# Placing the gathered rows of one expert table by a computed permutation, and reordering the work around it

## The chip, the cores and the metric

The kernel runs on the 8 cores of one Trainium2 chip. Each core has a matmul engine (PE, TensorE), VectorE (DVE), ScalarE (ACT), GpSimd (POOL), a queue engine (SP) and 16 DMA engines. The metric is the device time in microseconds of the slowest core. The cores share nothing but the inputs: each computes 32 of the 256 tokens.

## The reference

One layer of a streaming encoder: RMSNorm, a wide input projection, an mLSTM branch, a sliding-window attention branch, a gated merge, an output projection, and then the part that the change touches, a retrieval mixer over 16384 experts:

```python
q = (xt @ w_q).reshape(T, P_HEADS, 2, P_HALF)              # 8 heads
s = jnp.einsum('thcd,ckd->thck', q, sub_keys)              # 2 x 128 product keys
v1, i1 = lax.top_k(s[:, :, 0], P_TOPK)                     # 16
v2, i2 = lax.top_k(s[:, :, 1], P_TOPK)
best, pos = lax.top_k((v1[..., :, None] + v2[..., None, :]).reshape(T, P_HEADS, 256), P_TOPK)
e_idx = i1[pos // 16] * 128 + i2[pos % 16]                 # take_along_axis
g = jax.nn.softmax(best, axis=-1)
act = gelu(einsum('thkd,td->thk', expert_u[e_idx], xt))
out = einsum('thk,thkd->td', g * act, expert_v[e_idx])
```

A core thus needs 32 x 8 x 16 = 4096 row uses of `expert_u` and as many of `expert_v`; a row is 2048 float32, 8 KB.

## The kernel before

**The long first part** streams 41 blocks of weights (164 loads of 1 MB, SP's queue) through ScalarE and VectorE, which split each half unit into two parts (`hi_half`, `lo_half`), and PE (`products`). The change leaves it alone.

**The expert part** works in two passes, `a` = 0 and 1, of four heads each. Partition p holds head p // 32 of the pass and token p % 32; a pass has 16 columns k, the 16 experts of each such pair. GpSimd issues all gathers in the order of `gather_kind`: 16 columns "u" and 16 "v" of the first pass, 2 "list u", 16 "u" of the second, 8 "v", 2 "list v", 8 "v". There are `NB` = 13 buffers of 128 x 2048; gather m waits until gather m - 13 is used. A row index past the table moves no row, so a gather has up to 128 rows.

For "u", VectorE computes `dot(a, k)`, the product of the 128 gathered rows with the tokens. For "v", PE adds weight times row into PSUM bank 0 (`value`), whose weight matrix spreads partitions to tokens.

First pass: all 128 rows of "u" are loaded. For "v" each expert is loaded once: VectorE compares all names (`later_copies`), ScalarE counts (L807, `counted`), `choose` and `place` (a product on PE) put the kept names into `vidx`, `keep` (VectorE) hands them to GpSimd; the rows of column k are rotated by 8k partitions (`rotated(ident_twice, k)`, `LANES` = 8). The weights of the copies are merged with `merge` and `turn_merged` (PE) and `spread_out` (ScalarE).

Second pass: experts used twice or more go to a list of up to 256 rows, loaded once each for both tables. VectorE builds it with `hot`, `count_up`, `write_list` and PE with `table`, `offsets`, `row_of_each`, `list_out`; `listed` releases the two "list u" gathers. `find_listed(h)` then marks, eight columns at a time, which of the 16 x 128 uses are in the list (`listed_slot`); `alone` is the rest. The "u" and "v" gathers load only the alone rows, "u" in the partition of its use, "v" rotated by 8k as above (`place_all` on PE, `keep_all` on VectorE, `turn_weights`). `list_products` turns the list rows on PE, multiplies them with the tokens, and `look`, `add_looked` bring the results to their uses.

Each engine runs its list in a written order. PE: name_columns(0), places, place and merge of columns 0 to 7, turn_merged, values(0, 0), values(0, 1), table, offsets, row_of_each, list_out, merge(0, 2), merge(0, 3), turn_merged of both, values(0, 2), values(0, 3), name_columns(1), place_all, list_products, look, and the second pass's weights and values. VectorE: the 16 dots of the first pass with `choose`, `keep`, `weights(0, 0)` and `later_copies` between them, then routing(1), hot, weights(0, 1), count_up, write_list, find_listed, and the 16 dots of the second pass with mask_lists, keep_all, split_products, add_looked and weights between them. After the last value PE's bank is copied out (L1879) and stored.

Of the kernel before, what the change touches and what calls it, by code (L numbers as in the profile page):

```python
# [117 lines left out]
def block_program(nc, units, w_if, x_seq, x_near, x_own, norm2, consts_d, head_consts_d, small_d, subk_d,  # L118
                  expert_u, expert_v, out_d):
    with ExitStack() as ctx:  # L120
# [314 lines left out]
        def _(pool):  # L435
# [43 lines left out]
            for m, (kind, a, k) in enumerate(gather_kind):  # L479
                if kind == "u" and k % (TOP // 2) == 0:  # L480
                    if a == 0:
                        pool.wait_ge(idx_ready, k // (TOP // 2) + 1)
# [15 lines left out]
                if m >= NB:  # L498
                    before = gather_kind[m - NB][0]
                    if before == "u":  # L500
                        pool.wait_ge(dot_done, used_before(m - NB, "u"))
                    elif before == "list u":
                        pool.wait_ge(u_turned_mm, 4 * gather_kind[m - NB][2] + 4)
# [1487 lines left out]
```

## Time and profile before

| | |
|---|---|
| runs | 729.52, 714.28, 717.97 us; median 717.97 |
| profiled execution | 716.17 us, span of its slowest core 714.4 us (core 3) |
| spans of the cores | 702.4 to 714.4 us |
| HBM read, whole span | 245.97 MB, 345 GB/s |
| busy on core 3 | PE 591.0, DVE 593.9, ACT 450.0, POOL 121.1 us |

The profile is of one execution. Busy time counts the engine's own work, not its waits. The DMA share of a window is the mean busy share of the core's 16 DMA engines; GB/s is what they moved in it.

### The profile page before, as it was taken

The numbers are of one execution on the slowest core, as the hardware profiler recorded it, in microseconds if no ns is written. First come the engines' busy times: TensorE is split into PE (matmuls) and PEld (weight loads), VectorE is DVE, ScalarE is ACT, GpSimd is POOL, SyncE is SP. The second block draws the span as 40 slices with busy tenths as digits, with TensorE's granted clock in tenths as the row PEclk, the third lists the DMA queues.
The fourth block names the chain that finished last, engine by engine and source line by source line (L and its number), as shares of the span: only waits on it lengthen the run. The fifth ranks groups of instructions, "written<-read, shape, count | busy, mean of one in ns | idle before, by whom it ended". The sixth has DMA issues, their size and how long they took to land.

```text
span 714.4 us, 8602 instructions; the slowest of 8 cores (702.4 to 714.4 us)
## 1 busy us (share of the span) xinstructions
PE 591.0 (83%) x2916; PEld 413.3 (58%) x2916; DVE 593.9 (83%) x892; ACT 450.0 (63%) x621; POOL 121.1 (17%) x95
## 2 busy tenths in 40 slices
PE   2799999999979999999986998999849347498375
PEld 2667788888857766668964545433425333268331
DVE  4899787787798899989987988889889999857970
ACT  3787967766786788988976877777736841033000
POOL 1000000010010000000010000000046567166670
PEclk9999888888886999999997998999969657598578
DMA  8999999999999999999999999999999999799996
GB/s 279 343 300 342 344 347 327 312 290 301 328 294 304 310 336 340 333 347 326 349 334 350 335 339 336 344 347 337 340 340 339 345 338 327 251 316 339 332 327 231
DMA packets 34219, 232.21 MB, mean 325 GB/s; under 512 B 5757, under 2 KB 5773, under 8 KB 5973
## 3 DMA queue, kind: packets, MB, share of 16 engines
q1 hardware_dynamic: 24048, 174.34, 73.3%
q0 software_dynamic: 9968, 57.26, 23.8%
q8 instruction: 23, 0.38, 0.3%
q14 instruction: 20, 0.16, 0.1%
q10 hardware_dynamic: 160, 0.07, 0.1%
HBM read 245.97 MB, written 0.26 MB: 345 GB/s over the span
## 4 chain that ended last, share of the span: by engine, by line
PE 45%; DVE 23%; DMA 16%; issue 7%; ACT 6%; POOL 1%; POOLq 0%; DVEq 0%; SPq 0%; ACTq 0%
DMA raw<-in_units 12%; DVE wlo L1322 9%; PE PS L859 7%; PE PS L860 6%; PE PS L914 4%; PE PS L869 3%; PE PS L870 3%; PE PS L854 3%; PE PS L855 3%; PE PS L856 3%; ACT whi L535 3%; DMA gx<-in_expert_v,vidx 2%; DVE raw L1678 2%; PE PS L1045 2%; ACT same L807 2%
## 5 line engine op out<-in xcount | busy, mean ns | idle before, releaser
L1322 DVE TENSOR_TENSOR wlo<-raw,whi 128x1024 fp32r<-128x1024 f32 x328 | 387.2, 1225 | 47.2 <-PE PS L856 19.7
L535 ACT ACTIVATE whi<-raw 128x1024 fp32r<-128x1024 f32 x328 | 335.5, 1053 | 106.7 <-PE PS L856 32.4
L859 PE MATMUL PS<-whi,xt 128*128 128x512 f32 x288 | 128.1, 445 | 9.5 <-DVE wlo L1322 9.5
L860 PE MATMUL PS<-wlo,xt 128*128 128x512 f32 x288 | 121.6, 422 | 0.0
L859 PEld LDWEIGHTS PS<-whi,xt 128*128 128x128 f32 x288 | 60.4, 210 | 27.8 <-DVE wlo L1322 10.1
L860 PEld LDWEIGHTS PS<-wlo,xt 128*128 128x128 f32 x288 | 60.5, 210 | 9.7
L869 PE MATMUL PS<-whi,heads_t 128*64 128x512 f32 x128 | 57.5, 449 | 5.8 <-DVE wlo L1322 5.8
L870 PE MATMUL PS<-wlo,heads_t 128*64 128x512 f32 x128 | 53.7, 420 | 0.0
L914 PEld LDWEIGHTS PS<-const,ev 128*128 128x128 f32 (+1 forms) x272 | 37.6, 207 | 21.1 <-ACT ev L630 11.7
L914 PE MATMUL PS<-const,ev 64*128 64x32 f32 (+2 forms) x272 | 38.6, 287 | 12.0 <-ACT ev L630 8.7
L1678 DVE SCALAR_TENSOR_TENSOR raw<-raw,xw 128x2048 f32<-128x2048 f32 x17 | 38.4, 2289 | 5.1 <-DMA raw<-in_expert_u,eidx 4.7
L456 POOL TENSOR_TENSOR kt<-kt,sig 128x1024 f32<-128x1024 f32 x2 | 6.7, 3352 | 202.6 <-ACT sig L612 202.6
L869 PE MATMUL PS<-whi,xw_t 128*64 128x512 f32 x64 | 27.6, 432 | 12.5 <-DVE wlo L1322 12.0
L854 PE MATMUL PS<-whi,xt 128*128 128x512 f32 x80 | 34.8, 435 | 1.2 <-DVE wlo L1322 1.2
L856 PE MATMUL PS<-whi,xt 128*128 128x512 f32 x80 | 34.0, 425 | 0.0
L855 PE MATMUL PS<-wlo,xt 128*128 128x512 f32 x80 | 34.0, 425 | 0.0
L865 PE MATMUL PS<-whi,px 128*64 128x256 f32 x128 | 32.2, 291 | 0.1
L866 PE MATMUL PS<-wlo,px 128*64 128x256 f32 x128 | 31.7, 287 | 0.0
L869 PEld LDWEIGHTS PS<-whi,heads_t 128*64 128x64 f32 x128 | 18.6, 145 | 21.5 <-issue 12.0
L869 PE MATMUL PS<-whi,y_t 128*64 128x512 f32 x64 | 27.0, 422 | 2.4 <-DVE wlo L1322 2.3
L870 PE MATMUL PS<-wlo,xw_t 128*64 128x512 f32 x64 | 26.4, 413 | 0.0
L870 PE MATMUL PS<-wlo,y_t 128*64 128x512 f32 x64 | 26.0, 407 | 0.0
(374 smaller groups left out, 899.3 us busy)
## 6 DMA issues: line engine op xcount, KB each, us to landing
raw<-in_units SPq DMA_DIRECT2D x164, 1024.0 KB, 10.6
xs<-in_x_seq SPq DMA_DIRECT2D x2, 1024.0 KB, 7.9
raw<-in_expert_u,eidx POOLq DMA_INDIRECT x17
x<-in_x_own POOLq DMA_DIRECT2D x1, 256.0 KB, 7.6
out<-ev SPq DMA_DIRECT2D x1, 256.0 KB, 2.1
raw<-in_expert_v,vidx POOLq DMA_INDIRECT x14
gx<-in_expert_u,eidx POOLq DMA_INDIRECT x9
gx<-in_expert_v,vidx POOLq DMA_INDIRECT x9
```

The costliest lines, as they stand in the source:

```text
L535: act.activation(whi[:, u % HI, :], raw[:, n % RAW, (u % 2) * HW:(u % 2 + 1) * HW], ACT.Copy).then_inc(hi_made, 1)
L854: pe.matmul(o, xh, vh, start=first, stop=False)
L855: pe.matmul(o, xh, vl, start=False, stop=False)
L856: mm = pe.matmul(o, xl, vh, start=False, stop=last)
L859: pe.matmul(PS[:, b % 2, :], x, vh, start=first, stop=False)
L860: mm = pe.matmul(PS[:, b % 2, :], x, vl, start=False, stop=last)
L865: pe.matmul(o, x, vh[:, at], start=first and j == 0, stop=False)
L869: pe.matmul(PS[0:2 * OWN, b % 2, :], x, vh, start=first, stop=False)
L870: mm = pe.matmul(PS[0:2 * OWN, b % 2, :], x, vl, start=False, stop=last)
L914: mm = pe.matmul(fold_at(b)[:, i * w:(i + 1) * w], src[:, i * P:(i + 1) * P], f, start=True, stop=True)
L1322: dve.tensor_tensor(wlo[:, u % LO, :], raw[:, n % RAW, (u % 2) * HW:(u % 2 + 1) * HW], whi[:, u % HI, :].bitcast(F32), ALU.subtract).then_ ...
L1678: dve.scalar_tensor_tensor(rows, rows, 1.0, xw[:], ALU.mult, ALU.mult, accum_out=act_u[:, a, k:k + 1]).then_inc(dot_done, 1)
```

## The change

What it does, by engine:

- The second pass's columns of `expert_v` are no longer rotated. VectorE and PE compute for each partition a place (`place_of`) and for each alone use its rank in its column (`row_rank`, the `upto` product). `moved[k]` is the 128 x 128 matrix that takes the use of rank r to the partition whose place is r, so a column with n rows fills places 1 to n. The place of partition p is 1 + 16 (p % 8) + the rank of the block p // 8 among the 16 blocks, the block with the fewest rows so far first; that load counts the kept rows of the first pass and the alone uses of the second (`load`, `members_twice`). `place_all` and `turn_weights` use `moved` in place of the rotation. `expert_u` columns stay in the partition of their use.
- Columns 4 and 9 of the first pass's dots move to PE (`turn_own`, `own_products`), with copies by ScalarE (`turned_out`) and a small sum on VectorE (`own_dot`).
- GpSimd makes the added tables, after its table of place numbers and before the first gather, and waits for `find_listed` by quarters.
- PE's order: merge(0, 2) and (0, 3) around values(0, 1), ahead of the table; values(0, 2) ahead of the packing's products; name_columns(1) after list_products. VectorE's: weights(0, 1) ahead of routing(1), choose, keep and later_copies at other columns, one `experts` of 16 in routing(1), and keep_all, split_products, mask_lists, add_looked and weights of the second pass at later columns.

The diff without its declarations and its renumbered waits:

```diff
+PLACE_AT, TURNS, MEMBERS = 64, P // OWN, P // 16
+PE_DOTS = (4, 9)
+        half_turned = [t[:].rearrange("p k c -> p (k c)").bitcast(F32) for t in (hot_a, hot_b)]
+        moved = [same[:, MASK_AT[TOP] - 2 * 8 * P:MASK_AT[TOP]].bitcast(F32).rearrange("p (k c) -> p k c", k=8),
+     merged_t[:, 8 * P:].rearrange("p (k c) -> p k c", k=8)]
@@ GpSimd, after the table of place numbers
+pool.memset(load[:], 0.0).then_inc(upto_set, 1)
+pool.memset(members_twice[:], 1.0).then_inc(upto_set, 1)
+pool.wait_ge(upto_set, 4)
+pool.affine_select(members_twice[:], members_twice[:], [[0, 2], [-MEMBERS, P // MEMBERS], [0, MEMBERS]], ALU.is_ge, 0.0,
+                   base=0, channel_multiplier=1).then_inc(upto_set, 1)
+pool.wait_ge(upto_set, 5)
+pool.affine_select(members_twice[:], members_twice[:], [[0, 2], [MEMBERS, P // MEMBERS], [0, MEMBERS]], ALU.is_ge, 0.0,
+                   base=MEMBERS - 1, channel_multiplier=-1).then_inc(upto_set, 1)
+pool.iota(numbers[:, 0:1], [[0, 1]], base=0, channel_multiplier=1, allow_small_or_imprecise_dtypes=True
+          ).then_inc(upto_set, 1)
+pool.iota(numbers[:, 1:2], [[0, 1]], base=57, channel_multiplier=16, allow_small_or_imprecise_dtypes=True
+          ).then_inc(upto_set, 1)
@@ GpSimd, the loop over the gathers
-    if kind == "u" and k % (TOP // 2) == 0:
-        if a == 0:
-            pool.wait_ge(idx_ready, k // (TOP // 2) + 1)
-        else:
-            pool.wait_ge(flagged, 2 * (k // (TOP // 2)) + 1)
+    if kind == "u" and a == 0 and k % (TOP // 2) == 0:
+        pool.wait_ge(idx_ready, k // (TOP // 2) + 1)
+    if kind == "u" and a == 1 and k % 4 == 0:
+        pool.wait_ge(flagged, k // 4 + 1)
@@ ScalarE
+def turned_out(i):
+    if i:
+        act.wait_ge(lookup_mm, i)
+    for q in range(4):
+        act.wait_ge(u_turned_mm, 4 * i + q + 1)
+        act.activation(half_turned[q // 2][:, q % 2 * BLK:(q % 2 + 1) * BLK], PS[:, 4 + q, :], ACT.Copy
+                       ).then_inc(u_turned_sb, 1)
...
@@ ScalarE, main order
 names_out(0)
+turned_out(0)
 for h in range(2):
     for k in range(8 * h, 8 * h + 8):
+        if k == 4:
+            turned_out(1)
...
 spread_out(0, 1)
+for n in range(LISTS):
+    for q in range(4):
+        act.wait_ge(u_turned_mm, 4 * (len(PE_DOTS) + n) + q + 1)
+        act.activation(u_turned[:, n, q * BLK:(q + 1) * BLK], PS[:, 4 + q, :], ACT.Copy).then_inc(u_turned_sb, 1)
-for n in range(LISTS):
-    for q in range(4):
-        act.wait_ge(u_turned_mm, 4 * n + q + 1)
-        act.activation(u_turned[:, n, q * BLK:(q + 1) * BLK], PS[:, 4 + q, :], ACT.Copy).then_inc(u_turned_sb, 1)
@@ TensorE
-    pe.wait_ge(named, 2 * (a + 1))
+    pe.wait_ge(named, 2 + a)
-        pe.wait_ge(spread_done, TOP * a)
+        pe.wait_ge(u_turned_sb, 4 * (len(PE_DOTS) + LISTS))
+def loads():
+    pe.wait_ge(load_set, 1)
+    for g in range(TURNS):
+        pe.matmul(PS[:, 3, 0:2], members_twice[:, 0], load[:, g, :], start=(g == 0), stop=False)
+    pe.matmul(PS[:, 3, 0:2], members_twice[:, 0], load[:, TURNS, :], start=False, stop=True)
+    pe.matmul(PS[:, 3, PLACE_AT:PLACE_AT + TOP], upto[:, 0, :], alone, start=True, stop=True).then_inc(load_mm, 1)
+def load_row():
+    pe.wait_ge(load_set, 2)
+    pe.matmul(PS[:, 3, PLACE_AT:PLACE_AT + P // MEMBERS], load_sb[:, 0:1].to_broadcast([P, P]),
+              ident.rearrange("p (g s) -> p g s", s=MEMBERS)[:, :, 0], start=True, stop=True).then_inc(load_mm, 1)
+def place_row():
+    pe.wait_ge(load_set, 3)
+    pe.matmul(PS[:, 3, P:2 * P], place_of[:, 0:1].to_broadcast([P, P]), ident, start=True, stop=True).then_inc(load_mm, 1)
 def place_all():
-    pe.wait_ge(flagged, 4)
+    pe.wait_ge(moved_set, TOP)
-        mm = pe.matmul(PS[:, 1, 2 * k:2 * k + 2], rotated(ident_twice, k), choice[:, 1, k, :], start=True, stop=True)
+        mm = pe.matmul(PS[:, 1, 2 * k:2 * k + 2], moved[k // 8][:, k % 8, :], choice[:, 1, k, :], start=True, stop=True)
+def turn_own(i):
+    k = PE_DOTS[i]
+    pe.wait_ge(*landed("u", 0, k))
+    if i == 0:
+        pe.wait_ge(names_sb, 4)
+    for q in range(4):
+        if i:
+            pe.wait_ge(u_turned_sb, 4 * (i - 1) + q + 1)
+        for j in range(4):
+            mm = pe.transpose(PS[:, 4 + q, j * P:(j + 1) * P], gather_buf[k][:, (4 * q + j) * P:(4 * q + j + 1) * P], ident)
+        mm.then_inc(u_turned_mm, 1)
+def own_products(i):
+    if i:
+        pe.wait_ge(dot_done, PE_DOTS[i - 1] + 1)
+    for kc in range(KC):
+        if kc % 4 == 0:
+            pe.wait_ge(u_turned_sb, 4 * i + kc // 4 + 1)
+        mm = pe.matmul(PS[:, 3, i * 2 * OWN:(i + 1) * 2 * OWN], half_turned[kc // 8][:, kc % 8 * P:(kc % 8 + 1) * P],
+                       xw_t[:, kc, :].bitcast(F32), start=(kc == 0), stop=(kc == KC - 1))
+    mm.then_inc(lookup_mm, 1)
 def list_products():
-    pe.wait_ge(names_sb, 8)
+    pe.wait_ge(spread_done, TOP)
+    pe.wait_ge(moved_set, TOP)
...
 def turn_weights(g):
-        mm = pe.matmul(PS[:, 4 + g, (k % 4) * OWN:(k % 4 + 1) * OWN], rotated(ident_twice, k), w_diag[:, k, :],
+        mm = pe.matmul(PS[:, 4 + g, (k % 4) * OWN:(k % 4 + 1) * OWN], moved[k // 8][:, k % 8, :], w_diag[:, k, :],
@@ TensorE, main order, after x2_added
+turn_own(0)
+own_products(0)
+turn_own(1)
 pe.wait_ge(list_set, 1)
 place(0, 0)
+own_products(1)
 place(0, 1)
...
 values(0, 0)
+merge(0, 2)
+merge(0, 3)
 values(0, 1)
+turn_merged(0, 2)
+turn_merged(0, 3)
 table()
 offsets()
 row_of_each()
 list_out()
-merge(0, 2)
-merge(0, 3)
-turn_merged(0, 2)
-turn_merged(0, 3)
 values(0, 2)
+loads()
+load_row()
+place_row()
 values(0, 3)
-name_columns(1)
 place_all()
 list_products()
+name_columns(1)
 look()
@@ VectorE
+def experts(a, at, n=TOP // 2):
...
+    if a == 0:
+        dve.scalar_tensor_tensor(eidx[:, a, half], hk[:, 0, half], float(PK), hk[:, 1, half], ALU.mult, ALU.add
+                                 ).then_inc(idx_ready, 1)
...
 def routing(a):
...
-    experts(a, 0)
+    if a == 0:
+        experts(a, 0)
-    experts(a, 8)
+    if a == 0:
+        experts(a, 8)
+    else:
+        experts(a, 0, TOP)
+def own_dot(i):
+    k = PE_DOTS[i]
+    dve.wait_ge(lookup_mm, i + 1)
+    dve.scalar_tensor_tensor(prod, PS[:, 3, i * 2 * OWN:(i + 1) * 2 * OWN].rearrange("p (c t) -> p c t", c=2), 1.0,
+                             diag.unsqueeze(1).to_broadcast([P, 2, OWN]), ALU.mult, ALU.mult,
+                             accum_out=act_u[:, 0, k:k + 1]).then_inc(dot_done, 1)
 def weights(a, h):
...
-        step(dve.tensor_tensor(looked[:, half], left, alone[:, half], ALU.mult))
-        dve.tensor_tensor(w_diag[:, half], looked[:, half].unsqueeze(2).to_broadcast([P, 8, OWN]),
+        dve.tensor_tensor(w_diag[:, half], left.unsqueeze(2).to_broadcast([P, 8, OWN]),
...
+def find_listed(g):
+    at = slice(4 * g, 4 * g + 4)
+    if g == 0:
+        dve.tensor_scalar(choice[:, 1], name[:, 1, :].unsqueeze(2).to_broadcast([P, TOP, 2]), -float(EXPERTS), None, ALU.add)
...
+    for k in range(4 * g, 4 * g + 4):
+        ins = dve.tensor_scalar(slot_mask[k // 8][:, k % 8, :], list_rows, name[:, 1, k:k + 1], None, ALU.is_equal, ALU.add,
...
-    dve.scalar_tensor_tensor(eidx[:, 1, half], listed_slot[:, half], float(EXPERTS), name[:, 1, half], ALU.mult, ALU.add
+    dve.scalar_tensor_tensor(eidx[:, 1, at], listed_slot[:, at], float(EXPERTS), name[:, 1, at], ALU.mult, ALU.add
-    dve.tensor_scalar(choice[:, 1, half, 1], listed_slot[:, half], -1.0, 1.0, ALU.mult, ALU.add)
-    dve.tensor_scalar(alone[:, half], listed_slot[:, half], -1.0, 1.0, ALU.mult, ALU.add)
-    dve.scalar_tensor_tensor(choice[:, 1, half, 0], listed_slot[:, half], float(EXPERTS), name[:, 1, half], ALU.mult, ALU.add
-                             ).then_inc(flagged, 1)
+def add_load():
+    dve.wait_ge(upto_set, 8)
+    dve.tensor_reduce(load_sb[:, 0:1], last[:, 0, :], AX.X, ALU.add)
+    dve.tensor_copy(load[:, TURNS, 1:2], numbers[:, 0:1])
+    step(dve.tensor_scalar(alone, listed_slot, -1.0, 1.0, ALU.mult, ALU.add))
+    dve.tensor_reduce(load[:, 0:TURNS, 0], alone.rearrange("p (g k) -> p g k", g=TURNS), AX.X, ALU.add)
+    dve.scalar_tensor_tensor(load[:, TURNS, 0:1], numbers[:, 0:1], 1.0 / 1024, load_sb[:, 0:1], ALU.mult, ALU.add
+                             ).then_inc(load_set, 1)
+def rank_rows():
+    dve.wait_ge(load_mm, 1)
+    dve.tensor_tensor(row_rank[:], PS[:, 3, PLACE_AT:PLACE_AT + TOP], alone, ALU.mult)
+    dve.scalar_tensor_tensor(place_of[:, 0:1], PS[:, 3, 1:2], -2.0, numbers[:, 1:2], ALU.mult, ALU.add)
+    dve.tensor_scalar(load_sb[:, 1:2], PS[:, 3, 0:1], -1.0 / 32, None, ALU.add)
+    dve.tensor_copy(load_sb[:, 0:1], PS[:, 3, 0:1]).then_inc(load_set, 1)
+def number_places():
+    dve.wait_ge(load_mm, 2)
+    step(dve.tensor_scalar(often[:, 0:P // MEMBERS],
+                           PS[:, 3, PLACE_AT:PLACE_AT + P // MEMBERS], load_sb[:, 1:2],
+                           None, ALU.is_lt, ALU.add, accum_out=place_of[:, 1:2]))
+    dve.tensor_tensor(place_of[:, 0:1], place_of[:, 0:1], place_of[:, 1:2], ALU.add).then_inc(load_set, 1)
+def move_rows():
+    dve.wait_ge(load_mm, 3)
+    dve.wait_ge(merge_turned, 4)
+    for k in range(TOP):
+        dve.tensor_scalar(moved[k // 8][:, k % 8, :], PS[:, 3, P:2 * P], row_rank[:, k:k + 1], None, ALU.is_equal
+                          ).then_inc(moved_set, 1)
 def keep_all():
-    dve.tensor_copy(vidx[:, 1], PS[:, 1, 0:2 * TOP].rearrange("p (k c) -> p k c", c=2)[:, :, 0]).then_inc(v_ready, 1)
+    dve.tensor_scalar(vidx[:, 1], PS[:, 1, 0:2 * TOP].rearrange("p (k c) -> p k c", c=2)[:, :, 1], float(EXPERTS), None, ALU.add
+                      ).then_inc(v_ready, 1)
@@ VectorE, main order
 for k in range(TOP):
-    dot(0, k)
+    if k in PE_DOTS:
+        own_dot(PE_DOTS.index(k))
+    else:
+        dot(0, k)
-    if k in (5, 6, 9, 10):
-        choose(0, (5, 6, 9, 10).index(k))
-    if k in (6, 7, 10, 11):
-        keep(0, (6, 7, 10, 11).index(k))
-    if k == 7:
+    if k in (6, 7, 11, 12):
+        choose(0, (6, 7, 11, 12).index(k))
+    if k == 8:
-    if k in (3, 7):
-        for j in range(2 * k - 6, 2 * k + 2):
+    if k in (3, 6):
+        for j in range(0 if k == 3 else 8, 8 if k == 3 else TOP):
+    if k in (6, 9, 12, 13):
+        keep(0, (6, 9, 12, 13).index(k))
+weights(0, 1)
 routing(1)
 hot()
-weights(0, 1)
 count_up()
 write_list()
-find_listed(0)
-find_listed(1)
+for g in range(4):
+    find_listed(g)
+add_load()
+rank_rows()
+number_places()
+move_rows()
 for k in range(TOP):
     dot(1, k)
-    if k == 1:
+    if k == 2:
+        keep_all()
+    if k == 7:
+        split_products()
+    if k == 10:
         mask_lists()
-        keep_all()
-    if k == 5:
-        split_products()
         split_products()
-    if k == 8:
+    if k == 12:
         add_looked(0)
-    if k == 9:
+    if k == 13:
         weights(1, 0)
```

## Rows read from the trace of the kernel before

**Rows 1.** Spans of the cores: first to last instruction, mean granted TensorE clock.
```profile
core 2: 714.1 us, clock 0.861
core 3: 714.4 us, clock 0.866
```

**Rows 2.** Windows of core 3; after the times: PEclk, DMA share, GB/s.
```profile
560.00:562.00 2.00, 0.00 (x0) 0.00 (x0) 2.00 (x5) 2.00 (x3) 1.50 (x2) 1.00 1.02 356
618.00:620.00 2.00, 0.40 (x2) 0.13 (x2) 1.40 (x8) 0.00 (x0) 0.00 (x0) 0.50 0.67 258
620.00:622.00 2.00, 1.19 (x5) 1.18 (x6) 0.69 (x7) 0.00 (x0) 0.45 (x1) 0.50 0.31 131
622.00:624.00 2.00, 2.00 (x7) 0.88 (x6) 1.90 (x8) 0.00 (x0) 1.54 (x2) 0.50 0.00 0
624.00:626.00 2.00, 2.00 (x12) 1.28 (x11) 1.97 (x12) 0.54 (x1) 0.00 (x0) 0.99 0.74 160
660.00:670.00 10.00, 1.42 (x18) 1.20 (x16) 9.89 (x15) 0.30 (x1) 8.92 (x5) 0.67 1.00 338
```

**Rows 3.** The page's queue that GpSimd feeds: packets, MB, share.
```profile
q0 software_dynamic: 9968, 57.26, 23.8%
```

**Rows 4.** Timeline of core 3's POOL: start, us, operation [idle before].
```profile
527.10 1.07 POOL L507 DMA_INDIRECT gx<-in_expert_u,eidx  x1 [27.50 <-DVE eidx L1641]
...
621.55 1.00 POOL L513 DMA_INDIRECT raw<-in_expert_u,h_t  x1 [16.26 <-DVE h_t L1770]
...
675.75 2.28 POOL L513 DMA_INDIRECT raw<-in_expert_v,vidx  x1 [3.97 <-DVE raw L1678]
```

**Rows 5.** Timeline of core 3's DVE.
```profile
564.09 2.28 DVE L1678 SCALAR_TENSOR_TENSOR heads_buf<-heads_buf,xw 128x2048 f32<-128x2048 f32 x1
...
608.51 0.49 DVE L1637 TENSOR_TENSOR eq<-eq,tif 128x128 f32<-128x128 f32 x2
...
616.36 0.28 DVE L1748 TENSOR_SCALAR sq_t<-PS 128x128 f32<-128x128 f32 x1
...
620.60 0.16 DVE L1770 TENSOR_SCALAR h_t<-h_t 128x2 uint32<-128x2 f32 x1
...
634.59 2.36 DVE L1678 SCALAR_TENSOR_TENSOR raw<-raw,xw 128x2048 f32<-128x2048 f32 x1 [4.73 <-DMA raw<-in_expert_u,eidx]
...
690.43 0.96 DVE L1702 TENSOR_TENSOR parts<-piece,const 128x768 bf16<-128x768 bf16 x1
```

**Rows 6.** Last windows of core 7, then of core 0, then of core 1.
```profile
700.00:702.00 2.00, 0.93 (x11) 0.19 (x8) 0.00 (x0) 0.00 (x0) 0.00 (x0) 1.00 0.48 201
...
704.00:706.00 2.00, 1.09 (x11) 0.19 (x8) 0.00 (x0) 0.00 (x0) 0.00 (x0) 1.00 0.07 29
...
696.00:698.00 2.00, 1.93 (x16) 0.23 (x8) 0.00 (x0) 0.00 (x0) 0.00 (x0) 0.50 0.50 209
702.00:704.00 2.00, 1.45 (x12) 0.19 (x8) 0.00 (x0) 0.00 (x0) 0.00 (x0) 1.00 0.18 74
...
692.00:694.00 2.00, 1.06 (x8) 0.19 (x8) 0.00 (x0) 0.00 (x0) 0.00 (x0) 1.00 0.54 221
694.00:696.00 2.00, 1.07 (x8) 0.19 (x8) 0.00 (x0) 0.00 (x0) 0.00 (x0) 1.00 0.16 66
```

**Rows 7.** Timeline of core 3's PE.
```profile
614.33 1.89 PE L1164 MATMUL PS<-hot_b,hot_a 128*128 128x128 bf16 x16 [10.68 <-DVE hot_b L1742]
...
644.36 5.36 PE L1203 MATMUL PS<-const,raw 128*128 128x128 f32 x32
649.55 7.26 PE L1211 MATMUL PS<-xw_t,same 128*128 128x64 f32 x64
```

**Rows 8.** Timeline of core 3's ACT.
```profile
557.23 0.60 ACT L793 ACTIVATE names<-PS 128x512 uint16<-128x512 f32 x1 [0.30 <-PE PS L1117]
...
569.93 1.15 ACT L807 ACTIVATE same<-same 128x1152 bf16<-128x1152 bf16 x1
...
599.39 0.30 ACT L774 ACTIVATE act_g<-act_u,stat 128x8 f32<-128x8 f32 x1 [5.12 <-DVE gx L1678]
```

More of the change, by code:

```diff
@@ L227, in block_program @@
             spread = sb(late, "spread", [P, QUADS, TOP, OWN])
+            members_twice = sb(late, "members_twice", [P, 2, P])
+            load = sb(late, "load", [P, TURNS + 1, 2])
+            load_sb = sb(late, "load_sb", [P, 2])
+            numbers = sb(late, "numbers", [P, 2])
+            place_of = sb(late, "place_of", [P, 2])
+            row_rank = sb(late, "row_rank", [P, TOP])
         PS = ctx.enter_context(nc.psum_tensor("PS", [P, 8, BLK], F32))
@@ L502, in _ @@
                     elif before == "list u":
[L503 removed]
+                        pool.wait_ge(u_turned_mm, 4 * (len(PE_DOTS) + gather_kind[m - NB][2]) + 4)
                     else:
@@ L774, in gelu, with merged_out, turned_spread @@
                 act.activation(act_g[:, a, half], act_u[:, a, half], ACT.Gelu, scale=rs2).then_inc(gelu_done, 1)
+            def merged_out(a, g):
+                act.wait_ge(merge_mm, 4 * a + g + 1)
+                act.activation(merged[:, g * BLK:(g + 1) * BLK], PS[0:PARTS * OWN, 4 + g, :], ACT.Copy
+                               ).then_inc(merge_sb, 1)
+            def turned_spread(a, g):
+                act.wait_ge(merge_turned, 4 * a + g + 1)
+                for k in range(4 * g, 4 * g + 4):
+                    act.activation(spread[:, a, k, :], PS[:, 4 + g, (k % 4) * OWN:(k % 4 + 1) * OWN], ACT.Copy,
+                                   scale=last[:, a, k:k + 1]).then_inc(spread_done, 1)
             def spread_out(a, h):
@@ L779, in spread_out @@
                 for g in range(2 * h, 2 * h + 2):
-                    act.wait_ge(merge_mm, 4 * a + g + 1)
-                    act.activation(merged[:, g * BLK:(g + 1) * BLK], PS[0:PARTS * OWN, 4 + g, :], ACT.Copy
-                                   ).then_inc(merge_sb, 1)
+                    merged_out(a, g)
                 for g in range(2 * h, 2 * h + 2):
-                    act.wait_ge(merge_turned, 4 * a + g + 1)
-                    for k in range(4 * g, 4 * g + 4):
-                        act.activation(spread[:, a, k, :], PS[:, 4 + g, (k % 4) * OWN:(k % 4 + 1) * OWN], ACT.Copy,
-                                       scale=last[:, a, k:k + 1]).then_inc(spread_done, 1)
+                    turned_spread(a, g)
             def names_out(a):
@@ L1622, in drop8 @@
                 step(ins)
-            def experts(a, at):
-                n = TOP // 2
+            def experts(a, at, n=TOP // 2):
                 half = slice(at, at + n)
@@ L1777, in find_listed @@
                     step(dve.tensor_copy(list_rows, PS[:, 2, 0:LISTED]))
-                for k in range(8 * h, 8 * h + 8):
-                    ins = dve.tensor_scalar(slot_mask[h][:, k % 8, :], list_rows, name[:, 1, k:k + 1], None, ALU.is_equal, ALU.add,
+                for k in range(4 * g, 4 * g + 4):
+                    ins = dve.tensor_scalar(slot_mask[k // 8][:, k % 8, :], list_rows, name[:, 1, k:k + 1], None, ALU.is_equal, ALU.add,
                                             accum_out=listed_slot[:, k:k + 1])
@@ L1819, in add_looked @@
                 half = slice(8 * h, 8 * h + 8)
-                dve.wait_ge(lookup_mm, LISTS + 2 * h + 2)
+                dve.wait_ge(lookup_mm, len(PE_DOTS) + LISTS + 2 * h + 2)
                 for g in range(2 * h, 2 * h + 2):
```

12 lines of the change are left out of this document (4 added, 8 removed).

## The prediction

> **What bounds the kernel now.** I read the spans of the cores first [rows 1]: cores 2 and 3 end last, at 714.1 and 714.4 us. The kernel was run at 716.17 us in the profiled execution, so 1.8 us lie around the span; the median of the runs shown, 717.97, is 1.8 above that again. My sum is made against 716.17.
>
> Next come the windows: from the end of the streamed weights to the end, the DMA engines are full (share 0.98 to 1.00, 338 GB/s), whatever the other engines do [rows 2]. The end part moves expert rows of 8 KB. I counted them by drawing the inputs and following the routing: core 3 needs 2048 rows of expert_u and 1537 of expert_v in the first pass, then 256 list rows of each table and 1413 rows of each that are in no list, together 6923 rows, 56.7 MB; 0.5 MB of plain loads makes 57.2, and the queue shows 57.26 [rows 3]. The change moves the same rows. So it can only gain where the DMA engines are not all busy, and lose where it makes them idle. There are two such places on core 3. One is the hole at 618 to 626 us: shares 0.67, 0.31, 0.00, 0.74, together 4.6 us lost [rows 2]. With the first pass's loads issued, POOL waits 16.3 us for the list that VectorE writes at 620.6 [rows 4, 5]. The other is the drain at the end, where some DMA engines have rows left and others none: on core 7 the share is 0.48 from 700 us and 0.07 from 704 [rows 6].
>
> **How rows fall on DMA engines.** This decides the case. The packing counts load by blocks of eight neighbouring partitions (MEMBERS) and fills the columns of expert_v one member of each block after the other. It evens the engines only if one engine serves eight neighbours. The other layout I tried gives an engine two blocks of four partitions that lie 32 apart. I counted rows after the hole for both and let the drain run backwards from its end, with 0.315 us a row. Core 1 tells them apart: its windows show 0.54 x 16 = 8.6 and 0.16 x 16 = 2.6 engines still busy [rows 6]; eight neighbours give 3.8 and 2.0, fours give 6.4 and 2.4. On core 0, 0.18 x 16 = 2.9 [rows 6]; eights give 2.5, fours 2.9. The landing marks of single gathers, on the cores whose hole was complete, lean the same way. I take fours.
>
> The Trainium skill, "DMA: Bandwidth & Descriptors", section "The descriptor swizzle", says that in a transfer to 128 partitions each engine writes two groups of four partitions 32 apart. By that rule the packing misses its aim; the drains agree, though no row names an engine.
>
> **The price of a row.** With all engines busy a row takes 8192 B x 16 / 338 GB/s = 0.388 us on its engine; by the 6923 rows' own mean it is 0.384, which I use. With few busy it is faster: 209 GB/s at share 0.50 is 8192 x 8.0 / 209 = 0.314 us, 74 at 0.18 is 0.319 [rows 6]. I take 0.315.
>
> **Packing, counted.** A column of core 3 has 88 rows. They fill members 0 to 3 of every block (64 rows) and then 24 of members 4 to 7. With fours, eight engines serve the members 0 to 3 and get 8 rows each a column; the other eight get 3. Over all loads after the hole the heaviest engine goes from 217 to 256 rows, the light ones from about 208 to 169. Before: 208.6 x 0.384 + 8.4 x 0.315 = 82.7 us. After: the light ones are done after 169 x 0.384 = 64.9, then 87 x 0.315 = 27.4, together 92.3. That is +9.6 us. Core 2 (mean 211.2, heaviest 229 to 260, light ones 174): 86.7 to 93.9, +7.2. For the packing itself VectorE gets 16 compares of 128x128 out of PSUM, bounded by the 0.28 us one into sq_t and the 0.25 of those into eq [rows 5]: 4.0 to 4.5 us. I take 4, and with three round trips to PE at 0.5 to 1 us and small steps 7 us in all. VectorE now waits 4.7 us there for its first expert_u column [rows 5], and the list comes 2.4 earlier (below), so the dots start about 1.5 us late against DMA; hidden, as they are done some 20 us before the end (last parts at 690.4 [rows 5]). If that cover were gone it would cost those 1.5. POOL's six new instructions stand in its idle 27.5 us before the first gather [rows 4]: nothing.
>
> **The list, earlier.** Two columns (4 and 9) leave VectorE's dots: 2 x 2.2 less 2 x 0.25 for the small ones, 3.9 us [rows 5]. PE turns them (16 transposes, 5.36 / 2 = 2.7 us) and multiplies (7.26 / 2 = 3.6) [rows 7] from 558.7, where the clock is still 1.00 [rows 2]; done at 564.5, where VectorE comes at 564.1 [rows 5]: 0.4 of wait. ScalarE's eight copies of 0.60 and their start put the counting of the first eight columns back by 5.3 us, from 571.1 to 576.4 [rows 8], which `choose` meets now one column later: 0.3. Column 9 is waited for at about 581 and ready by 578. One `experts` of 16 in place of two of 8 in routing(1): the fixed part of seven pairs, 1.5 us less (two compares of 0.49 a half [rows 5]). weights(0,1) moves ahead of routing(1): same 2.2 us, but it waits for the gelu, 0.4 after the last dot [rows 8], behind spread_out(0,0) on ScalarE, which ends about 595; and it uncovers the table's product on PE (1.89 us, now under weights(0,1)) [rows 7]: 2.0 late. Sum: 3.9 - 0.4 - 0.3 + 1.5 - 0.4 - 2.0 = 2.3 us; the bounds are -1 (table and gelu both later by a cold PE) and 5.4 (both hidden). The list then shows at 618.3, and the hole of core 3 shrinks from 4.6 to 2.3; core 2's smaller one by 1.4. The merges moved ahead of the table run while PE idles (10.7 us before the table's product [rows 7]); `values(0,2)` ahead of `loads` runs beside find_listed on VectorE. Finding the list by quarters gives the first expert_u gather 1.6 us earlier, behind 6 us of list rows: nothing. The v_ready of columns 4 to 7 comes some 7 us later by the same shifts, while four columns of expert_v (96 rows each, 4 x 6 x 0.384 = 9 us) are queued: hidden. place_all in front of name_columns and the later mask and weights steps end near 684 in place of 691.4: no gain, DMA ends last.
>
> **Sum.** Core 3: +9.6 - 2.3 = +7.3. Core 2: +7.2 - 1.4 = +5.8. Both count the light engines as finishing together and the gathers as issued when now; POOL will issue the second half of expert_v 5 to 10 us earlier, since dots are not broken by mask and weights steps (it waits 4.0 us before 675.75 [rows 4]), worth 1 to 2 us. So core 3 ends at 714.4 + 7.3 - 1.5 = 720.2, core 2 at 718.4. Time 720.2 + 1.8 = 722.0 us.
>
> **Rivals.** (1) One engine does serve eight neighbours. Then core 3's heaviest goes from 229 to 217 rows, -3.8, and -2.3 for the list; core 2's from 226 to 223 only, -1.0 and -1.4: 711.7, time 713.5. For it: the rotation by eight partitions and the list's layout assume it. Against: core 1's drain. Chance 0.10. (2) Slower: a row of a heavy engine stays at 0.384 when the light ones run dry, since eight engines still share one path: 256 x 0.384 = 98.3 for 82.7, +15.6 - 2.3 = +13.3, 729.5; beyond 2% once VectorE's late start costs 3 us more by holding back buffers. For it: nobody in the trace shows eight engines for long; against: 209 GB/s at share 0.50. Chance 0.10. (3) own products run at half the clock and VectorE stands at column 4 for 6.5 us more: the list comes 4.2 late instead of 2.3 early, 728.5. Against: the clock is 1.00 until 562 [rows 2]. Chance 0.05. (4) The packed and the old loads drain alike (fuller engines of expert_u meet light ones of expert_v): only the hole, 714 to 716. Chance 0.05.
>
> **How the numbers follow.** The forecast holds 0.70, with a range of its own of 717 to 727. The range 713 to 729 takes in rivals 1, 3 and 4. A measurement of this kernel can't tell less than 2% from no change, 14 us: faster 0.03, same 0.87, slower 0.10, nearly all from rival 2.
>
> **What would show it.** The hole shrinks to about 2 us of lost share and the list gathers issue 2.3 us sooner after the first pass. In the last 25 us the DMA share should fall to about 0.5 at some 205 GB/s and stay there, on every core; if instead it stays at 0.99 and drops within 3 us, the eights were right. Compares of `moved` at 0.21 to 0.28 us. VectorE's wait at column 4 under 1 us. The forecast is wrong if drains don't lengthen, or if POOL waits for dots or values long enough to leave DMA idle between 640 and 690.

## Result and profile after

The changed kernel takes 719.8 us (median of 11 runs), the kernel before 714.5 beside it: ratio 1.0061, 95% interval 1.0039 to 1.0084. Measured again in the third set of the experiments it was 1.0085 (1.0055 to 1.0115). So it is slower by 0.6 to 0.9%, within the 2% of "no change". The forecast, 722.0 against 716.17, is 1.0081.

In the profiled execution of the changed kernel cores 0 and 1 ran disturbed, at a lower clock, and so did cores 4 to 7 in the second profile of the blocks of two fours below; ratios and mean spans leave such runs out, and single readings are of other cores, save the phase of core 0 (194.2) and that of core 5 (180.9). Spans of the changed kernel, beside [rows 1]:

```profile
core 0: 725.2 us, clock 0.838
...
core 3: 706.1 us, clock 0.908
...
core 7: 715.6 us, clock 0.900
```

Windows of core 3, beside [rows 2] and [rows 6] (stretch, its length, busy time of PE, its weight loads, DVE, ACT and POOL, then PEclk, DMA share, GB/s):

```profile
600.00:610.00 10.00, 5.90 (x36) 3.75 (x40) 5.59 (x26) 0.06 (x1) 1.99 (x2) 0.50 0.94 308
610.00:618.00 8.00, 4.31 (x38) 2.00 (x30) 6.29 (x35) 0.00 (x0) 5.27 (x6) 0.93 0.96 372
...
640.00:660.00 20.00, 8.70 (x85) 8.29 (x84) 19.76 (x27) 3.67 (x5) 17.30 (x11) 0.78 0.92 315
660.00:680.00 20.00, 14.76 (x107) 7.45 (x107) 13.90 (x30) 1.16 (x4) 13.71 (x11) 0.62 0.96 325
680.00:684.00 4.00, 4.00 (x46) 2.75 (x47) 0.68 (x3) 0.56 (x2) 0.00 (x0) 1.00 0.99 340
684.00:688.00 4.00, 1.97 (x20) 0.19 (x8) 0.00 (x0) 0.00 (x0) 0.00 (x0) 1.00 0.56 217
688.00:692.00 4.00, 2.72 (x13) 0.41 (x16) 0.00 (x0) 0.00 (x0) 0.00 (x0) 0.60 0.50 211
692.00:696.00 4.00, 1.79 (x16) 0.19 (x8) 0.00 (x0) 0.00 (x0) 0.00 (x0) 0.93 0.51 213
696.00:700.00 4.00, 3.31 (x16) 0.46 (x16) 0.00 (x0) 0.00 (x0) 0.00 (x0) 0.50 0.31 131
```

Two things are to be seen. The hole of [rows 2] is nearly gone: 0.94 and 0.96 where there were 0.67, 0.31, 0.00. And the drain is a plateau at one half: as many rows move as eight engines would, which fits eight with rows left and eight with none. Every core shows it, at a share of 0.50 to 0.51 and, where a window lies wholly in it, 209 to 215 GB/s. Here are the same 4 us windows of core 7:

```profile
688.00:692.00 4.00, 1.45 (x12) 0.16 (x8) 0.00 (x0) 0.00 (x0) 0.00 (x0) 1.00 0.51 211
692.00:696.00 4.00, 1.51 (x12) 0.42 (x16) 0.00 (x0) 0.00 (x0) 0.00 (x0) 0.83 0.50 213
696.00:700.00 4.00, 3.43 (x16) 0.23 (x8) 0.00 (x0) 0.00 (x0) 0.00 (x0) 0.50 0.50 213
```

VectorE of core 3, beside [rows 5]: the wait for ScalarE's counts, the wait for the table, the list written, the three round trips of the packing, its 16 compares, the first dot.

```profile
564.78 0.17 DVE L1816 TENSOR_SCALAR choice<-copies 128x4 f32<-128x4 f32 x1 [2.13 <-ACT same L850]
...
602.51 0.29 DVE L1853 TENSOR_SCALAR sq_t<-PS 128x128 f32<-128x128 f32 x1 [1.98 <-PE PS L1207]
...
606.76 0.16 DVE L1875 TENSOR_SCALAR h_t<-h_t 128x2 uint32<-128x2 f32 x1
...
618.82 0.17 DVE L1904 TENSOR_TENSOR row_rank<-PS,lists_sb 128x16 f32<-128x16 f32 x1 [2.35 <-PE PS L1236]
...
620.30 0.23 DVE L1912 TENSOR_SCALAR_CACHE_REDUCE sq_t<-PS,load_sb 128x16 f32<-128x16 f32 x1 [1.11 <-PE PS L1241]
...
621.79 2.16 DVE L1922 TENSOR_SCALAR same<-PS,row_rank 128x128 f32<-128x128 f32 x8 [1.05 <-PE PS L1247]
623.87 2.15 DVE L1922 TENSOR_SCALAR merged_t<-PS,row_rank 128x128 f32<-128x128 f32 x8
625.94 2.27 DVE L1776 SCALAR_TENSOR_TENSOR raw<-raw,xw 128x2048 f32<-128x2048 f32 x1
```

POOL's wait for the list, beside the 16.26 us of [rows 4]:

```profile
607.71 1.00 POOL L536 DMA_INDIRECT raw<-in_expert_u,h_t  x1 [14.75 <-DVE h_t L1875]
```

**A measure that spans don't give.** Cores reach the first expert row at very different times, so I took from the DMA records of each core the time from its first expert row (8 KB) to its last, leaving out the 32 rows of that size that GpSimd loads long before: the expert phase. Kernel before: 185.7, 178.6, 179.3, 178.0, 180.3, 183.7, 180.8, 185.9 us on cores 0 to 7, mean 181.5. Changed: 194.2, 187.9, 184.3, 181.0, 178.8, 182.3, 183.5, 188.4, mean 185.0. In the profile before, cores 2 and 3 began it at 530.0 and 531.7 us, all others at 517.8 to 521.6. They ended last [rows 1] because they began last, not because their phase was long.

### The profile page after: what moved, and what is told of

The parts are those of the page before. It is cut to its first block, busy times and chain, and to the rows that moved or that the text cites. A ratio compares the mean times of both kernels' runs of the same rounds, so it can differ in the third digit from the quotient of the medians.

```text
span 725.2 us, 8859 instructions; the slowest of 8 cores (701.7 to 725.2 us)
## 1 busy us (share of the span) xinstructions
PE 625.1 (86%) x3028; PEld 428.4 (59%) x3028; DVE 595.3 (82%) x904; ACT 452.0 (62%) x629; POOL 121.7 (17%) x101
## 4 chain that ended last, share of the span: by engine, by line
PE 51%; DVE 23%; DMA 14%; issue 6%; ACT 5%; POOL 0%; DVEq 0%; SPq 0%; POOLq 0%; ACTq 0%
DVE wlo L1416 10%; DMA raw<-in_units 8%; PE PS L912 8%; PE PS L913 7%; PE PS L902 5%; PE PS L903 4%; DMA gx<-in_expert_v,vidx 4%; PE PS L1336 3%; PE PS L957 3%; DVE raw L1776 3%; ACT whi L558 3%; PE PS L897 2%; PE PS L899 2%; PE PS L898 2%; PE PS L1088 2%
## 5 line engine op out<-in xcount | busy, mean ns | idle before, releaser
L902 PE MATMUL PS<-whi,xt 128*128 128x512 f32 x288 | 122.1, 424 | 10.7 <-DVE wlo L1416 10.6
L903 PE MATMUL PS<-wlo,xt 128*128 128x512 f32 x288 | 115.9, 402 | 0.0
L902 PEld LDWEIGHTS PS<-whi,xt 128*128 128x128 f32 x288 | 55.5, 193 | 31.0 <-DVE wlo L1416 13.9
L912 PE MATMUL PS<-whi,heads_t 128*64 128x512 f32 x128 | 59.8, 467 | 1.8 <-DVE wlo L1416 1.8
L903 PEld LDWEIGHTS PS<-wlo,xt 128*128 128x128 f32 x288 | 55.7, 193 | 9.2
L913 PE MATMUL PS<-wlo,heads_t 128*64 128x512 f32 x128 | 56.1, 438 | 0.0
L1776 DVE SCALAR_TENSOR_TENSOR raw<-raw,xw 128x2048 f32<-128x2048 f32 x16 | 36.1, 2283 | 0.0
L897 PE MATMUL PS<-whi,xt 128*128 128x512 f32 x80 | 32.3, 404 | 2.2 <-DVE wlo L1416 2.2
L899 PE MATMUL PS<-whi,xt 128*128 128x512 f32 x80 | 31.4, 393 | 0.0
L898 PE MATMUL PS<-wlo,xt 128*128 128x512 f32 x80 | 31.3, 391 | 0.0
L912 PE MATMUL PS<-whi,y_t 128*64 128x512 f32 x64 | 30.8, 481 | 0.1
L913 PE MATMUL PS<-wlo,y_t 128*64 128x512 f32 x64 | 30.1, 470 | 0.0
L913 PE MATMUL PS<-wlo,xw_t 128*64 128x512 f32 x64 | 29.3, 458 | 0.0
```

Source lines behind the costliest of these rows:

```text
L897: pe.matmul(o, xh, vh, start=first, stop=False)
L898: pe.matmul(o, xh, vl, start=False, stop=False)
L899: mm = pe.matmul(o, xl, vh, start=False, stop=last)
L902: pe.matmul(PS[:, b % 2, :], x, vh, start=first, stop=False)
L903: mm = pe.matmul(PS[:, b % 2, :], x, vl, start=False, stop=last)
L912: pe.matmul(PS[0:2 * OWN, b % 2, :], x, vh, start=first, stop=False)
```

## Experiments

They ran in three sets. The kernel before took 719.6, 726.4 and 724.6 us in them (medians of 25 to 29 runs), so only ratios compare across sets; every ratio below is to the kernel before of the same set. "Phase" is the mean expert phase of the eight cores in the one profile; "mean span" is the mean of one core's span over the runs behind a ratio. In the second and third set it has dearer rows, 0.39 us for 0.38.

**One engine or two, by themselves.** Edit, behind the last gather of the kernel before (the output is unchanged):

```
+PROBED = ([(0, 8)], [(0, 4), (32, 36)], [(0, 32)], [(0, P)])
+for i in range(len(PROBED)):
+    for k in range(6):      # rows outside PROBED[i] are out of bounds
+        pool.indirect_dma_start(out=gather_buf[k], in_=expert_v, in_offset=...probe[:, i, k:k + 1]...)
+    pool.wait_ge(probed, 16 * 6 * (i + 1))
```

> The kernel before with 24 more gathers behind it, in four stages of six: rows for partitions 0 to 7 only, for 0 to 3 and 32 to 35, for 0 to 31, for all 128; the other rows are out of bounds. If an engine serves two groups of four, 32 apart: the first stage runs on 2 engines (share 0.12, 24 rows each), the second on 1 (share 0.06, 48 rows, about 15 us), the third on 8 (24 rows each, 7.5 us). If it serves eight neighbours: the first on 1 engine (about 15 us), the second on 2, the third on 4 (48 rows each, 15 us). The last: 48 rows of each engine at 0.38 us, 18 us, under either.

Windows of its core 3: first, second and third stage, and three of the fourth:

```profile
706.00:709.00 3.00, 0.00 (x0) 0.00 (x0) 0.00 (x0) 0.00 (x0) 0.23 (x1) 0.50 0.15 55
722.00:726.00 4.00, 0.00 (x0) 0.00 (x0) 0.00 (x0) 0.00 (x0) 0.00 (x0) 0.50 0.06 27
737.00:740.00 3.00, 0.00 (x0) 0.00 (x0) 0.00 (x0) 0.00 (x0) 0.00 (x0) 0.50 0.47 186
745.00:748.00 3.00, 0.00 (x0) 0.00 (x0) 0.00 (x0) 0.00 (x0) 2.26 (x3) 0.50 1.00 410
748.00:752.00 4.00, 0.00 (x0) 0.00 (x0) 0.00 (x0) 0.00 (x0) 0.99 (x1) 0.50 1.01 426
756.00:760.00 4.00, 0.00 (x0) 0.00 (x0) 0.00 (x0) 0.00 (x0) 0.00 (x0) 0.50 1.01 305
```

And POOL, which waits for the whole of a stage before the next one:

```profile
705.24 0.99 POOL L531 DMA_INDIRECT raw<-in_expert_v,probe  x1 [0.27 <-issue]
710.64 0.99 POOL L531 DMA_INDIRECT gx<-in_expert_v,probe  x1 [4.41 <-DMA raw<-in_expert_v,probe]
...
728.98 0.99 POOL L531 DMA_INDIRECT gx<-in_expert_v,probe  x1 [11.06 <-DMA raw<-in_expert_v,probe]
```

The same 48 rows take 8.8 us (first row's start to last row's end) when they go to partitions 0 to 7, and 15.4 us when they go to 0 to 3 and 32 to 35; on all cores 8.7 to 9.4 and 15.4 to 16.5. Over the second stage the share is 0.063, one sixteenth: one engine, 0.32 us a row. The first has 0.118, two engines; in the windows 55 GB/s against 27. The third, 32 neighbouring partitions, shows 0.47, eight engines, where blocks of eight neighbours would keep four busy. That settles it for the partitions probed: one engine serves two groups of four partitions 32 apart, for gathers with most rows out of bounds too. The Trainium skill, "DMA: Bandwidth & Descriptors", section "The descriptor swizzle", gives for a transfer to 128 partitions just these sets, 0 to 3 with 32 to 35 for its engine 0; the probe agrees, 15.4 us against 8.8.

**The packing, with the blocks that an engine serves.** The block table comes from an input of 66 KB in place of POOL's affine_selects; the rest is as in the change. The first pair of lines writes as a formula what POOL makes in the changed kernel.

```
-block, member = p // 8, p % 8
+block, member = 8 * (p >> 6) + ((p >> 2) & 7), (p & 3) + 4 * ((p >> 5) & 1)
-ident.rearrange("p (g s) -> p g s", s=MEMBERS)[:, :, 0]
+ident.rearrange("p (h e a m) -> p h e a m", h=2, e=2, a=8)[:, :, 0, :, 0]
```

> The changed kernel, but the packing balances blocks of two groups of four partitions 32 apart. Theory (one DMA engine serves such a block): the heaviest engine of core 3 goes from 256 to 216 rows after the hole, core 7's from 268 to 224, core 0's from 276 to 238, so the long drain goes and 8 to 10 us with it: ratio to the kernel before 0.994 (0.990 to 0.997), the last 25 us at a DMA share of 0.98 until some 3 us before the end. Rival (one engine serves eight neighbours): this layout now misplaces the rows, the heaviest engine of core 3 goes from 217 to 255: ratio 1.012 to 1.02. Second rival (the loss is not the packing's layout): still 1.006.

Measured: 0.9955 (0.9913 to 0.9996), phase 178.5. The plateau is gone. Core 3, one window at the list and its last three:

```profile
610.00:618.00 8.00, 5.75 (x36) 1.52 (x34) 7.15 (x35) 0.00 (x0) 5.34 (x6) 0.71 0.61 199
...
688.00:692.00 4.00, 4.00 (x40) 1.05 (x32) 0.00 (x0) 0.00 (x0) 0.00 (x0) 0.92 0.99 309
692.00:696.00 4.00, 1.76 (x20) 0.35 (x16) 0.00 (x0) 0.00 (x0) 0.00 (x0) 1.00 0.88 307
696.00:700.00 4.00, 2.89 (x20) 0.39 (x19) 0.00 (x0) 0.00 (x0) 0.00 (x0) 0.74 0.19 80
```

**The same blocks of eight, their members in another order.** The table comes from the input here too, in which the changed kernel's order would be the line with the minus.

```
-table[:, P] = 1 + 16 * (p & 7) + 2 * (same_block * p).sum(1)
+table[:, P] = 1 + 16 * (2 * (p & 3) + ((p >> 2) & 1)) + 2 * (same_block * p).sum(1)
```

> The changed kernel with the same blocks of eight neighbours and the same ranks; only the order in which the members of a block are filled is changed, from 0,1,2,...,7 to 0,4,1,5,2,6,3,7. If one engine serves eight neighbours nothing can change: ratio to the kernel before stays 1.006. If it serves two groups of four, the heaviest engine of core 3 goes from 256 to 221 rows, core 7's from 268 to 236, core 0's from 276 to 244: ratio 0.995 (0.991 to 0.998).

Measured: 0.9973 (0.9937 to 1.0009), phase 179.5. The number of rows in each block of eight is that of the changed kernel, row for row, and 5.5 us of the phase are gone; the interval lies clear of the changed kernel's 1.0039 to 1.0084. The source of the table is no rival: the kernel with the packing's work kept, below, makes it on POOL and its phase is 180.8. So the harm is not in the blocks as such. It is that members 0 to 3 of all blocks belong to only eight engines and were filled first.

**The order alone.** No packing and none of its work: the old rotation (`rotated(ident_twice, k)` in place_all and turn_weights, `choice` from `listed_slot`).

> The changed kernel without the packing and its work (rotation by eight partitions a column as before), with all the rest: two dots on TensorE, the new order, quarters. Theory: only the gains are left, 2.3 us of the hole and 1 to 2 us of earlier loads: ratio to the kernel before 0.995 (0.993 to 0.998), and the drain looks like the one before. Rival (the new order costs what was lost): 1.004 or more.

Measured: 0.9981 (0.9945 to 1.0016), phase 180.6. The gain has the forecast sign and less than the forecast size; the interval holds 0.995 as well as no gain.

**The packing's work without its effect.** As the change, with loads, ranks and 16 compares, but the gathers and the turned weights use the rotation.

> The changed kernel with all of the packing's work (loads, ranks, 16 compares, the waits for them), but the values are gathered and turned by the old rotation. Theory (that work is hidden, only where the rows go costs time): as the kernel with the order only, ratio to the kernel before 0.998 (0.995 to 1.001). Rival (the 9.5 us of VectorE's work, or list_products waiting for it, is what was lost): 1.005 or more.

Measured: 1.0023 (0.9983 to 1.0062), phase 180.8. The ratio is above the expected range, and its interval excludes neither theory nor rival. The phase does better: 180.8 with the work, 180.6 without it, and 187.3 in the changed kernel of the next set, whose work is the same and whose rows go elsewhere.

**All 16 dots on VectorE** (`PE_DOTS = ()`, with the blocks of two fours).

> The kernel with blocks of two fours, but VectorE makes all 16 dots of the first pass; nothing of expert_u's columns 4 and 9 goes over TensorE and ScalarE. By the prediction's terms the list comes 3.9 - 0.4 - 0.3 = 3.2 us later; with choose's wait of 2.1 us as the changed kernel shows it, also gone, only 1.4 us later. A hole grows by as much on cores that have one; core 0, which has none, stays. Ratio to the kernel before 0.996 to 0.999 where the one with the two dots moved has 0.9955. Rival (the moved dots cost as much as they give): no difference, 0.9955.

Measured: 1.0005 (0.9960 to 1.0050), above the expected range, which its interval covers; phase 181.2. POOL issues the first list gather 91.7 us after the first expert row (mean of the cores), against 89.5 and 91.2 in the two profiles with the dots moved. Theory favoured, not shown: the intervals overlap, and these two profiles, of one kernel, differ by 1.7 us themselves.

**Places by one key.** A block with many expert_u rows gets fewer expert_v rows in every column (first-pass values at half weight, then at full).

```
+key = 16 * member + load of its block      # one row of 128 keys over PE
-dve.tensor_scalar(often[:, 0:16], ..., is_lt, add, accum_out=place_of[:, 1:2])
+dve.tensor_scalar(often, PS[:, 3, 2 * P:3 * P], load_sb[:, 1:2], None, is_lt, add, accum_out=place_of[:, 1:2])
```

> The blocks of two fours, and places by one key per partition, 16 x member + load of its block (first-pass values at half weight), so that a block with much of expert_u gets fewer rows in every column and not only in the last. Rows of the heaviest engine after the hole (mean): core 0 238 to 231 (222), core 7 224 to 220 (214), core 3 216 to 213; with the first values core 0 349 to 336 (328), core 7 323 to 316. Theory: 2 to 4 us less on core 0, which ends last: ratio to the kernel before 0.990 to 0.994, against 0.9955. Rival (the drain is no longer what ends core 0): no change, 0.9955.

> As the one before, with the first-pass values at full weight. Over all loads the engines are then even (core 0 333 for a mean of 328, core 7 314 for 311), but after the hole alone core 0 has 236 and core 3 223 for 209. If engines keep their lead over the hole, core 0 (no hole) gains most here; cores with a hole, as 3, lose 2 to 3 us against the half weight. Ratio 0.990 to 0.996.

Half weight: 0.9978 (0.9912 to 1.0043), phase 181.1: the expected gain is not shown. Full weight: 727.6 us median of 6 runs beside 726.4 of before, too few for an interval, so it says nothing; phase 181.7, core 0 184.0, core 6 184.9. This set had no plain blocks of two fours to compare with, so I ran both, the changed kernel and one more in one set.

> The changed kernel as it is, for a comparison on the same chip with the next three. By what its runs gave so far: ratio to the kernel before 1.006; from the first expert row to the last one 185 us in the mean of the eight cores, 181.5 in the kernel before.

Measured: 1.0085 (1.0055 to 1.0115), phase 187.3.

> The kernel with blocks of two fours once more, beside the changed one. Theory: 0.990 to 0.992 of the changed kernel's time, as 0.9955 stands to 1.006; from the first expert row to the last one 178.5 us in the mean of the cores. Rival (the difference of the first runs came from the chips and not from the layout): within 0.003 of the changed kernel.

Measured: 0.9969 (0.9939 to 0.9999), phase 181.6: 0.9885 of the changed kernel, 8 us. The two intervals are far apart, so the layout of the blocks is the cause and not a difference of chips. The mean spans of the two kernels differ by 4.9 to 10.2 us on every one of the eight cores.

> The places by one key per partition (16 x member + load of its block, first-pass values at half weight), beside the kernel with blocks of two fours on one chip. Theory: 2 to 4 us less on core 0, ratio 0.003 to 0.005 below that of the blocks of two fours. Rival (what makes the engines even in count is lost again where POOL has no free buffer to load into): no difference, or 0.002 above.

Measured: 0.9951 (0.9923 to 0.9979), phase 181.2. That is 0.002 below the blocks of two fours, with intervals that overlap, so no gain is shown. In the profiles core 0 does what was expected, 187.6 to 183.7 us, but core 5 goes from 180.9 to 184.0 (186.3 in the earlier set), against my count of its rows. The mean spans say the same: core 0 719.1 to 717.5, core 5 709.3 to 715.2. Why is open.

**The table ahead of the turns on TensorE.**

```
-turn_merged(0, 2); turn_merged(0, 3); table(); offsets(); row_of_each(); list_out()
+table(); offsets(); turn_merged(0, 2); row_of_each(); turn_merged(0, 3); list_out()
```

> The kernel with blocks of two fours; on TensorE the product for the table stands ahead of the two turns of the merged values, which go into the gaps of the list's chain. VectorE now stands 2.0 to 2.6 us for that product. Theory: the wait falls to about 1 us, the list comes 1.3 to 1.9 us earlier on cores with a hole, their expert phase gets as much shorter; core 0, without one, stays: ratio 0 to 0.002 below the blocks of two fours. Rival (TensorE reaches the table late because the values ahead of it run late): the wait stays.

Measured: 0.9921 (0.9892 to 0.9950), phase 180.9, the lowest ratio of all. But not by the expected way. VectorE's wait for the table is 1.2 to 2.0 us on the eight cores (changed kernel 1.2 to 2.0 in this set), and the list isn't earlier (90.6 us after the first row, 91.2 before). The wait is mostly the product itself, which starts 0.06 us after hot_b on the cores looked at and takes 1.07 us at a granted clock of 1.00 (core 5) and 1.89 at 0.50 (core 0); before this edit TensorE was late for it only on some cores (1.3 us on core 3 of the first profile of two fours). The intervals of this one and of the blocks of two fours still overlap, so I claim no gain for this edit.

## Why the prediction came out

**Right: engines and blocks.** The step that decided the sign, an engine serves fours 32 apart and the packing makes eight engines heavy, is shown by the probe, by the plateau on every core, by the reordered members and by the blocks of two fours in one set with the changed kernel. Rival 1 (eights) is refuted by all of them.

**Right: the price of a row with few engines busy.** 8192 x 8 / 213 = 0.308 us and 0.311 at 211; I take 0.309, forecast 0.315. Rival 2 (0.384 stays) is refuted by the plateau's 211 to 213 GB/s; it was the whole of the 729.5.

**Too long: the drain of the packing on core 3, in its +9.6 us.** The forecast has 27.4 us at one half. The first profile has some 13.5 (0.56 from 684, 0.31 from 696), the second, taken in the third set, some 16:

```profile
700.00:704.00 4.00, 2.61 (x16) 0.34 (x16) 0.00 (x0) 0.00 (x0) 0.00 (x0) 0.66 0.51 217
...
712.00:716.00 4.00, 2.29 (x16) 0.37 (x16) 0.00 (x0) 0.00 (x0) 0.00 (x0) 0.87 0.40 166
```

13.9 us less at one half are 7 us of share. Of these some 1.8 lie earlier, at 0.92 and 0.96 between 640 and 680, where the kernel before has 0.99 and 0.98 (a weak form of the idle DMA that the prediction named as a sign against it). Where the rest is, no run shows. Nor is it shown what limits how far the light engines run ahead. One would think of the buffers, of which one comes free only when its slowest row has landed, but POOL's lines speak against it:

```profile
636.09 1.93 POOL L536 DMA_INDIRECT raw<-in_expert_u,eidx  x1 [0.28 <-issue]
...
651.19 1.94 POOL L536 DMA_INDIRECT gx<-in_expert_v,vidx  x1 [0.27 <-issue]
653.40 1.09 POOL L536 DMA_INDIRECT gx<-in_expert_v,vidx  x1 [0.27 <-issue]
```

From 633.5 to 666 POOL issues sixteen gathers. All but the first start 0.27 or 0.28 us after the end of the one before, so they don't wait for a buffer; eleven take 1.9 to 2.9 us where others take 1.00. A column comes about every 2 us. By my count a column of expert_v brings a light engine three rows, an estimated 3 x 0.384 = 1.2 us of work, so it lives on what it has queued.

How much core 3 lost is less certain than one pair of profiles makes it look. There its phase grew by 3.0 us (178.0 to 181.0), where +7.3 - 1.5 = 5.8 was forecast. In the third set its mean span grew by 8.7 us (713.4 to 722.2, 22 and 8 runs), core 0's by 6.6.

The sum was also wrong in counting from the hole on. With the hole shut the engines should keep their lead across it, and all rows count: the heaviest engine has 449 of 432.7 before, and after the change 484, the eight light ones 390 in the mean. That gives 432.7 x 0.384 + 16.3 x 0.309 = 171.2 before; after, 390 x 0.384 + 94 x 0.309 = 178.8, +7.6 in place of +9.6. This sum is no law either: by the same count the heaviest engine of cores 4 and 5 gets 35 and 31 rows more, and the phases of these cores are 1.5 and 1.4 us shorter.

**Too small in this profile: the hole, -2.3 us.** On core 3 it went from 4.6 us lost to 0.9 (0.6 and 0.3 in the windows above), so -3.7. With +7.6 that is +3.9, against the 3.0 measured. But the hole varies as much as it shrank: the blocks of two fours, with the same order of work, lost 3.1 us at 0.61 in the window above, where the list gathers came 90.5 us after the first row. So the -3.7 can't be put down to the change alone. The list itself came earlier by less than forecast: first row to written list 88.9 us before (620.6 - 531.7), 87.2 after (606.8 - 519.6), 1.7; POOL's first list gather in the mean of all cores 91.0 and 89.7, 1.3. What else shuts the hole was not separated; the first-pass values issued later by the new order, and heavy engines that still have rows when the list is late, would both do it.

**Mis-sized inside the list's chain.** choose's wait for ScalarE's counts was 0.3 us, measured 2.13 (the other profiles with both dots moved have it at 0.1 to 2.6 on most cores; where it is missing, VectorE had in most cases stood 0.3 to 1.24 us at column 4 instead). The table at 2.0 late was right: 1.98. The gelu at 0.4: 0.37. Column 4 without a wait on core 3, forecast under 1 us; in other profiles 1.24. Rival 3, own products at half the clock, did not come.

**Mis-sized, but hidden: the packing's work.** 10.0 us from the last quarter's indices (616.0) to the first dot (625.9) for a forecast of 7: the three round trips took 2.35, 1.11 and 1.05, the first behind values(0,2) on TensorE, and not 0.5 to 1 each. The compares took 4.3 for 4. The kernel with this work kept and unused says that it costs nothing that the phase shows; its ratio, 1.0023 against 0.9981 without the work, leaves a small cost possible.

**Wrong: which core ends last.** The sum stood on cores 2 and 3, since they had the longest spans [rows 1]. They had only started late. Core 0, with the most rows (7289) and before the change the longest phase but one, is last in both profiles of the changed kernel (phase 194.2 and 194.7), and last in 8 of 9 and 5 of 8 of the runs behind the two ratios. The forecast method on core 0 gives +5.1 (heaviest 248 to 276 of a mean of 221.9). Measured are +8.5 in the first pair of profiles, with the 194.2 excepted above and thus perhaps too much, and +6.6 of mean span in the third set. So that the forecast ratio of 1.0081 lies between the measured 1.0061 and 1.0085 is in part luck: the mechanism was right, the core was not, and terms too large and too small met.

Rival 4 said that packed and old loads drain alike; the plateau refutes it. Its price, the hole alone at 714 to 716, is what the order alone gives: 0.9981, or 715 on 716.17.

## What to carry to other kernels

Before you balance work over DMA engines, measure which partitions share one: six gathers to eight chosen partitions answered it here in 15 us. Here a drain that stood at one half on every core was the sign of a wrong guess. If a layout is uncertain, fill it in an order that is harmless under both; here another order of the members took the ratio from 1.0061 to 0.9973. And judge cores by the length of the bound phase, not by their spans: a span also holds when the phase began.

## Not expected of the hardware

With few rows in flight elsewhere a core's 16 engines do more than 338 GB/s. In the probe's fourth stage core 3, the first to reach it, shows 410 and 426 GB/s at shares of 1.00 and 1.01 and then 305 at 1.01 some ten microseconds later, when by their own clocks the other cores are in the same stage. So 0.384 us a row with all engines busy seems to be what is left by the other cores, and 0.31 to 0.32 what an engine can do: 0.32 alone, 0.308 with eight busy, 0.308 to 0.320 with sixteen (8192 x 16 / 426 and / 410). The clocks of the cores are not aligned in the records, so that part is inferred. The Trainium skill, "DMA: Bandwidth & Descriptors", section "Where 436 GB/s comes from", puts what the 16 ports of SBUF can take at 435 GB/s and a core's half of its HBM at about 358; the windows of 410 and 426 lie between the two.

The start of the expert phase differs by up to 20 us between cores and sets (516 to 538 us), more than any edit here moves. I take it for the source of most of the spread of these kernels' times; no run separates it.
